# Dropping the 2 KB alignment between two regions of the on-chip arena

### What does this kernel compute?

```python
def first_block(x, ...):
    h = x
    for l in range(DEPTH):                       # DEPTH = 1
        h = h + hybrid_mixer(rms_norm(h, norm1_g[l]), w_in[l], ...)
        h = h + hierarchical_moe(rms_norm(h, norm2_g[l]), ...)   # 32 experts, top 2, 1024 -> 512 -> 1024
    return rms_norm(h, final_g)

def second_block(x, ...):
    h = x
    for layer in range(DEPTH_2):                 # DEPTH_2 = 2
        u = rmsnorm(h, norm_mix[layer])
        mix = hgrn2_mixer(...) if layer % 2 == 0 else dilated_attention_mixer(...)
        h = h + mix
        h = h + swiglu_ffn(rmsnorm(h, norm_ffn[layer]), ffn_w_in[layer], ffn_w_down[layer])
    return rmsnorm(h, final_norm)

def swiglu_ffn(u, w_in, w_down):
    gate, up = jnp.split(u @ w_in, 2, axis=-1)
    return (jax.nn.silu(gate) * up) @ w_down
```

### What does the change do?

The start of region `at_a` was brought up to the same remainder modulo T*4 = 2048 bytes as `at_hi`, the start of `w_hi`. It is now rounded up to 32 bytes alone. With the sizes of this kernel `at_a` becomes 104,096 bytes behind the arena's start instead of 104,448: `at_a`, `at_b`, `at_x`, and every tile in them, lie 352 bytes lower, and 1696 bytes past a multiple of 2048 counted from the arena's start. `raw`, `w_hi`, `w_lo`, `res`, `con` and `par` stay where they were. No instruction is added, removed or moved in order.

```diff
         at_con = at_res + TB * D * 4
         at_par = at_con + (C_N * 4 + 31) // 32 * 32
-        at_a = at_par + max(P1_N, P2_N, P3_N) * 4
-        at_a += (at_hi - at_a) % (T * 4)
+        at_a = at_par + (max(P1_N, P2_N, P3_N) * 4 + 31) // 32 * 32
         at_b = at_a + 24 * T * 4
         at_x = at_b + 28 * T * 4
         arena_end = at_x + 608
```

### Where does the old version spend its time?

How to read it: one execution, slowest core, us unless ns; L and a number is a source line. 1 busy time by engine, 2 the same in 40 slices (tenths; PEclk the granted TensorE clock), 3 DMA queues, 4 the chain that set the end, 5 groups by cost and what they waited for, 6 DMA issues and landing times.

```text
span 2205.6 us, 26187 instructions
## 1 busy us (share of the span) xinstructions
PE 2042.7 (93%) x10346; PEld 1547.4 (70%) x10346; DVE 900.0 (41%) x1197; ACT 659.4 (30%) x846; POOL 382.2 (17%) x364
## 2 busy tenths in 40 slices
PE   6997878778987889999899999999999999999998
PEld 5896743223332368888778888888889988888887
DVE  5526450001100036777764333336765234333332
ACT  3434211000000026666543222223222423221232
POOL 0000220000000004555521100102445001100100
PEclk9998979999999999999999999999999999999999
DMA  5220279999999962111212222222223222222220
GB/s 214 77 96 20 109 299 413 421 421 421 412 421 421 422 273 77 58 62 73 84 42 92 96 102 93 100 107 98 91 84 127 99 96 86 101 100 96 95 96 38
DMA packets 55936, 365.64 MB, mean 166 GB/s; under 512 B 8768, under 2 KB 8864, under 8 KB 13728
## 3 DMA queue, kind: packets, MB, share of 16 engines
q1 hardware_dynamic: 49392, 350.46, 40.6%
q0 software_dynamic: 6448, 13.82, 1.7%
HBM read 358.43 MB, written 15.26 MB: 169 GB/s over the span
## 4 chain that ended last, share of the span: by engine, by line
PE 69%; DMA 16%; DVE 7%; issue 5%; ACT 2%; POOL 1%; SPq 0%; DVEq 0%; POOLq 0%; ACTq 0%
PE bank L586 19%; PE bank L588 19%; PE bank L587 19%; DMA moe_w<-weights_in 14%; PE bank L848 3%; PE bank L888 2%; PE bank L865 1%; DVE o_tmp L2502 1%; POOL k_rot L2905 1%; DVE k_dec L2478 1%; PE bank L998 1%; PE bank L1321 1%; PE bank L714 1%; DMA raw<-weights_in 1%; PE bank L1099 1%
## 5 line engine op out<-in xcount | busy, mean ns | idle before, releaser
L586 PE MATMUL bank<-u_hi,w_hi 128*128 128x512 f32 x1152 | 456.9, 397 | 1.0 <-issue 1.0
L588 PE MATMUL bank<-u_hi,w_lo 128*128 128x512 f32 x1152 | 449.1, 390 | 0.0
L587 PE MATMUL bank<-u_lo,w_hi 128*128 128x512 f32 x1152 | 448.9, 390 | 0.0
L1908 DVE TENSOR_TENSOR w_lo<-raw,w_hi 128x2048 fp32r<-128x2048 f32 x96 | 223.9, 2332 | 304.5 <-ACT w_hi L1372 304.2
L848 PE MATMUL bank<-moe_w,xe 128*64 128x512 f32 x960 | 231.6, 632 | 63.8 <-DMA moe_w<-weights_in 62.7
L1372 ACT ACTIVATE w_hi<-raw 128x2048 fp32r<-128x2048 f32 x96 | 183.5, 1912 | 263.5 <-PE bank L588 262.0
L586 PEld LDWEIGHTS bank<-u_hi,w_hi 128*128 128x128 f32 x1152 | 216.9, 188 | 47.1 <-issue 3.8
L587 PEld LDWEIGHTS bank<-u_lo,w_hi 128*128 128x128 f32 x1152 | 216.8, 188 | 46.0 <-issue 2.4
L588 PEld LDWEIGHTS bank<-u_hi,w_lo 128*128 128x128 f32 x1152 | 216.6, 188 | 45.6
L848 PEld LDWEIGHTS bank<-moe_w,xe 128*64 128x64 f32 x960 | 81.5, 144 | 212.7 <-issue 212.6
L586 PE MATMUL bank<-w_hi,u_hi 128*128 128x256 f32 (+1 forms) x640 | 192.6, 301 | 3.6 <-issue 3.6
(11 more groups left out here) (470 smaller groups left out, 2825.9 us busy)
## 6 DMA issues: line engine op xcount, KB each, us to landing
moe_w<-weights_in SPq DMA_DIRECT2D x192, 1024.0 KB, 24.6
raw<-weights_in SPq DMA_DIRECT2D x128, 1024.0 KB, 4.8
y_pairs<-pair_rows SPq DMA_DIRECT2D x4, 1024.0 KB, 7.9
res<-x_in SPq DMA_DIRECT2D x1, 2048.0 KB, 7.7
token_rows<-xn POOLq DMA_DIRECT2D x4, 512.0 KB, 3.5
v_rows<-vals SPq DMA_DIRECT2D x2, 1024.0 KB, 5.6
vals<-v_rows SPq DMA_DIRECT2D x2, 1024.0 KB, 6.5
out<-out_tile SPq DMA_DIRECT2D x4, 512.0 KB, 2.6
```

The lines of the kernel that those rows point to most:

```text
L586: nc.tensor.matmul(out_ap, a_hi, b_hi, start=first, stop=False)
L587: nc.tensor.matmul(out_ap, a_hi, b_lo, start=False, stop=False)
L588: return nc.tensor.matmul(out_ap, a_lo, b_hi, start=False, stop=last)
L1908: nc.vector.tensor_tensor(w_lo[:, n % 2], raw[:, n % RAW], w_hi[:, n % 2].bitcast(F32), ALU.subtract) \
```

### How fast was the old version?

| | |
|---|---|
| time, median of 3 runs | 2208.71 us (2207.32 to 2212.56) |
| time of the profiled execution | 2207.32 us |
| its span, first to last instruction | 2205.6 us |
| TensorE busy | 2042.7 us (93%) |
| VectorE busy | 900.0 us (41%) |
| ScalarE busy | 659.4 us (30%) |
| GpSimd busy | 382.2 us (17%) |
| mean granted clock of TensorE | 0.978 |
| read from DRAM | 358.43 MB |

### What was expected?

It took TensorE to bound most of the program and the weight stream the expert stage; 0 us of engine time plus 0 to 3 us of stream time gave 2210 us, with 2197 to 2230 us in 8 cases of 10.

### What happened to the run time?

Slower: a run takes 1.6% more time than it did.

| | before | changed |
|---|---|---|
| time, median | 2209.37 us (2207.32 to 2212.56, 4 runs) | 2243.48 us (2243.22 to 2247.23, 4 runs) |
| ratio | 1 | 1.0158, 95% interval 1.0146 to 1.0172 |
| time of the profiled execution | 2207.32 us | 2247.23 us |
| span | 2205.6 us | 2245.3 us |
| mean granted clock of TensorE | 0.978 | 0.976 |

The kernel became slower by 1.6%, some 35 us. (The ratio with its interval rests on more runs than the four of the row above, 31 of the changed kernel; the two medians alone give 1.0154.) Lines of the changed kernel are numbered one lower: L585, L586 and L587 are the three products that were L586, L587 and L588.

A forecast was written before the change was run, and what follows sets the result against it.

The forecast's parts named there:

- The step that the change adds no instruction, byte or wait: Whole kernel: nothing added or removed, tiles from at_a move 352 bytes; only address-dependent instruction or transfer times can matter.
- The term of 0 us for engine time: All engine work: address changes were put at 0 us in sum, judged from weight-load durations.
- a weight load out of par: Evidence for 0 us: load from par, 1440 bytes off the grid, 190 ns; from supposed u_hi, on it, 188 ns.
- The term of 0 to 3 us for the stream of the experts' weights: Expert stage, 390 to 770 us, bound by the weight stream: a guess of 0 to 3 us more.
- at worst 4 us: Smaller slower case: four of twelve expert slots move; a third of the stream 3% slower adds 4 us to 380.
- The rival: Three-product matmuls: simultaneous w_hi and u_hi reads collide, giving 2227 to 2240 us; slower outcomes overall got 0.33.
- Its stretch and its 228 ns per product: 192 L586 matmuls, a third of their triples' products, begin within 131.6 us: 228 ns each product.
- as much again on the rest: The rival's second part: products beyond the 3456 of u_hi with w_hi or w_lo add another 17 us.

### Why was the prediction wrong?

The main cause of the measured outcome: a float32r matmul with 512 moving columns, repeated back to back with a weight load beside each, ran slower in every placement tried in which its moving tile and the tile of its weights did not lie at the same remainder modulo 256 bytes (float32r is the type of the tiles that the three-product matmuls read). The change moved the activations by 352 bytes against the weights and so raised the median of these matmuls from 389 to 397 ns, and their spacing from 225.6 to 233.2 ns (399 against 386 matmuls in 90 us, at a granted clock of 1.00 both times; from start to start, 227 to 234 ns). There are 3 x (1152 + 272 + 96 + 64) = 4752 of them with u, hid, ao and o moving, and the lines of the three products, in the chain that ended last, take 57% of the span: 4752 x 7.0 to 7.6 ns is 33 to 36 us, and 1.58% of 2209.37 us, the measured loss, is 35 us. (The 240 in which w moves against hid rose too, from 389 to 399, 392 and 394 ns.)

Point by point:

- **The step that the change adds no instruction, byte or wait, so that only a dependence on addresses can move the time.** Right. Both traces hold 26,187 instructions, and the same 365.64 MB were moved.
- **The term of 0 us for engine time, that is, that no engine instruction's time depends on its address.** This is the step that failed; the runs showed 7.6 ns more on each of 4752 matmuls, 36 us. It was read from a weight load out of par, a tile off the grid, that takes 190 ns where one in the big products, taken for a load of u_hi, takes 188. That row could not answer the question, for three reasons. It is the duration of the weight load, and this did not change in the slow kernel either: 188 ns there too. What grew is the matmul beside it, and only the matmul's duration or the spacing shows that. Second, it compared tiles by their own address, while the experiment with the whole arena 32 bytes higher shows that this is without effect (ratio 1.0006); what has to be compared is pairs. Third, the row taken for a load of u_hi was a load of w_hi: the name ahead of the comma is the moving tile. Loads that are of u_hi, in the products where w_hi moves, took 192 ns at the median, more than the one out of par. The trace of before held no clean comparison for 512 moving columns at all, since all float32r pairs of that shape lay at multiples of 512 bytes from each other. That was a reason for a wider range, not for a zero.
- **The term of 0 to 3 us for the stream of the experts' weights, at worst 4 us.** The bound held. 420 GB/s in the window from 390 to 770 us became 419, and TensorE's waits for the weights at the first expert product went from 54.4 to 55.0 us there.
- **The rival, that the reads of u and w at the same time collide at the new relative offset: 5 ns on each of 3456 products, 17 us, and as much again on the rest, 2227 to 2240 us.** Its condition, the offset between the two tiles, is what mattered, and its time is near what was measured; that it is a collision of reads was not shown. Its stretch and its 228 ns per product were the right measure. It was 7.6 ns instead of 5, and 4752 products instead of 3456; as much again on the rest overcounted the others, as the products with 256 moving columns lost nothing (the mean of those with w_hi and u_hi stayed at 288 ns). Its top is mis-added as well: 2210 and twice 17 us are 2244, not 2240. So part of its nearness to 2243 us is luck: too few nanoseconds, made up for by too many products.

What speaks for the pair as the cause, and against all else that moved along: with the regions aligned to 64 bytes but still 320 bytes off, the kernel stayed at 1.0109; a shift of 32 bytes was enough for 1.0123; one of 256 bytes cost nothing (0.9994). With only the second region shifted, by 32 bytes, the products of u_hi and w_hi kept 389 ns while those of hid_hi and w_hi in the same execution took 396 ns, and the time rose by 0.29%. The address of hid_hi by itself is no cause either: with everything moved up by 32 bytes together, it lay at that same address and its products took 389 ns. And with both regions 32 bytes lower, u_hi kept 389 ns against wif_hi, a weight tile in the second region that had moved along, and took 396 ns against w_hi, which had not.

What was not shown is the circuit. The runs fit the reading that the stream of the moving tile and the load of the next weights, both read from on-chip memory at the same time, get in each other's way depending on which 256-byte phase each is in; but no matmul was run without a weight load beside it, so this stays a reading. The Trainium skill, "TensorE: Matmul & The Clock Gate", section "Step-by-step: what each phase is for", says that TensorE has two independent read ports and that "Loading the next tile's weights doesn't steal SBUF read bandwidth from the running matmul." In this case the loads of 188 ns did run beside the matmuls, but the placement of the two tiles still changed the pace by 3% (7.6 of 225.6 ns), and the measurement decides. Also open is why the loss differs between 4 and 8 ns at different distances, and why the products with 256 moving columns lose nothing.

### What carries over to other kernels?

Where TensorE runs float32r matmuls back to back with a new set of 128 weight columns for every 512 moving columns, place the tiles that meet in one matmul at the same remainder modulo 256 bytes; in this kernel that was worth 1.6%, for at most 255 bytes of padding (2 KB of alignment was more than needed: 256 bytes off that grid cost nothing). To judge a change of placement, compare pairs and not tiles, and look at the spacing of matmuls in a window with nothing else in it: the durations of the weight loads in these products (188 ns) and the instruction counts stay as they are, and the waits hardly change.

### What did the runs show of the hardware that was not expected?

- Distance of the moving from the stationary tile, modulo 256 bytes, for a 128x512 float32r matmul: remainder 0 gave 389 ns; remainders 128, 192, 224 and 160 gave 393, 395, 396 and 397 ns; remainder 32, with only the second region moved, gave 396 ns.
- Products with 256 moving columns did not lose: 283 ns at the median before, 280 ns with the region 32 bytes off.
- The experts' products, with 512 moving columns but 64 columns of weights and tiles that are float32 and not float32r, did not lose either: 592 ns at the median before and after, though their stationary tile xe moved by 352 bytes against the eight slots that it meets. One burst of 128 of them took 27.1 us from its first to its last start, before and after. Which of the two differences spares them was not tested. The first line is of the kernel before, the second of the changed one:

```profile
L848 PE MATMUL bank<-moe_w,xe x960: 592/592/1116, 308.1 to 783.5; 128*64 128x512 f32 x192
```

```profile
L847 PE MATMUL bank<-moe_w,xe x960: 592/592/1116, 310.3 to 786.9; 128*64 128x512 f32 x192
```

- A tile's own alignment to 64 bytes had no effect that shows: with the whole arena 32 bytes higher the ratio was 1.0006 (0.9996 to 1.0016). Nor had it for transfers into a tile: 419 GB/s with four of the twelve slots 352 bytes lower, against 420.
